# One row transfer per expert: ScalarE gathers an expert's weighted rows on partitions, GpSimd scatters 4 KB rows

## Chip, cores and metric

The kernel runs on one core of a Trainium2 chip. The metric is the device time of the whole kernel in microseconds, here the median of three runs. Below, PE is TensorE, DVE is VectorE, ACT is ScalarE, POOL is GpSimd, and SP is SyncE, which issues most loads.

## The reference

Two transformer blocks are applied to 512 tokens of width 1024, in float32. The part that matters is the mixture of experts in the first block. Each token picks 4 of 32 experts; each expert computes for its tokens a gated layer of width 1024, and the outputs, weighted, are added to the tokens' rows.

```python
SEQ, D_MODEL, N_EXPERTS, TOP_K, D_EXPERT = 512, 1024, 32, 4, 1024
def moe_ffn(h, w_router, b_router, w_gate_up, b_gate_up, w_down, b_down):
    logits = (hf @ w_router) + b_router
    top_v, top_i = lax.top_k(logits, TOP_K)
    top_w = jax.nn.softmax(top_v, axis=-1)
    ...
    def expert_block(args):
        xb, e = args
        gu = xb @ w_gate_up[e] + b_gate_up[e]
        gate = jnp.minimum(gu[:, :D_EXPERT], SWIGLU_LIMIT)
        up = jnp.clip(gu[:, D_EXPERT:], -SWIGLU_LIMIT, SWIGLU_LIMIT)
        glu = gate * jax.nn.sigmoid(SWIGLU_ALPHA * gate)
        return ((up + 1.0) * glu) @ w_down[e] + b_down[e]
    ...
    y = jnp.zeros((t + 1, d), out.dtype).at[row_tok].add(out * row_w[:, None].astype(out.dtype))
```

## The kernel before

Each engine runs its own program, and semaphores order them. The experts are taken one after the other, in a hardware loop of n1 = 31 rounds between a first and a last part; round i does gate/up of expert i + 1, then down of expert i. An expert has room for 96 rows (`CAP`, three groups of 32 slots). A row of 1024 values is held as four quarters of 256: slot s = 32 g + r of quarter j stands on partition 32 j + r, group g. So every transfer of rows moves quarter-rows of 1 KB, and the DRAM tensors h_rows and x_rows are declared as 2048 quarter-rows, where token t has the rows 4 t to 4 t + 3.

**Weights.** SP loads 12 chunks of 1 MB per expert (8 of w_gate_up in rows of 8 KB, 4 of w_down in rows of 4 KB) into a ring of 12 slots, ring_a and ring_b (L562 to L569, loop at L583). A slot is loaded again as soon as TensorE has used it (`m_used`), and TensorE waits for each chunk's own semaphore (`m_raw`).

**One round**, in the order of the data. VectorE builds the list of slots (`select`, L1531 to L1550), TensorE turns it (L1950), and `indices` (L1552 to L1564) writes idx0, the quarter-row number of each slot; idx1 and idx2 are the lists of the two experts before. It waits for the scatter of the round before, since it overwrites idx2. GpSimd gathers xg from h_rows with idx0 in three indirect transfers (`gather`, L745 to L751), VectorE transposes it into xe (`x_transpose`, L1584), and TensorE uses it in the gate/up matmuls (L1973). VectorE and ScalarE compute the activation, act_t is its transpose (L1578), and TensorE's down matmuls (L1987) leave the expert's output in PSUM banks 3 and 4. ScalarE copies it, times the slot's weight, to ye (`y_evacuate`, L1077 to L1083), and GpSimd adds it to x_rows in three indirect transfers with addition (`scatter`, L754 to L761). A slot without a token has a row number out of bounds and moves nothing. `hold` (L739) is a one-element instruction on GpSimd that keeps its indirect transfers in order.

**Who waits.** TensorE waits for m_pick, m_bias_sb, m_x (xe) and m_sum before gate/up, and for m_at (act_t) and m_y (ye copied) before down. GpSimd's order in a round is gather of expert i + 2, then scatter of expert i. VectorE's order is select, indices, swiglu, pick_row, x_transpose, act_transpose. ScalarE's is bias_evacuate, gate, y_evacuate. `link` (in `moe_vector`) makes VectorE wait for its own last result, and counts these steps per round.

**Behind the loop.** SP waits for the last scatter, then loads x from x_rows (L539). TensorE adds b_down's part (L1799), and between its third and fourth tile runs two small products that need oh_b and rel_w (L1795, L1796), which GpSimd loads after its last scatter.

Of the kernel before, what the change touches and what calls it, by code (L numbers as in the profile page):

```python
# [47 lines left out]
C_QUAD = C_OWN + P  # L48
C_EYE = C_QUAD + 1
C_ALL = C_EYE + MAXB + 1  # L50

# [4 lines left out]
def shape_constants():  # L56
# [17 lines left out]
    c[:, C_OWN:C_OWN + P] = np.arange(P)[None, :] % QUAD == p[:, None] % QUAD  # L74
    c[:, C_QUAD] = p // QUAD
    c[:, C_TOK:C_TOK + T] = P * np.arange(T)[None, :] + p[:, None] + CAP
    c[:, C_EXP:C_EXP + NE] = np.arange(NE)
# [38 lines left out]
def program(nc, A, out):  # L116
    ctx = ExitStack()
    with ctx:
# [54 lines left out]
        act_t = at("act_t", K(21), [P, GROUPS, QF])  # L173
        ye = at("ye", K(24), [P, GROUPS, QF])
        bias_gu = at("bias_gu", K(36), [3 * NE, 2 * D], BF16)
# [4 lines left out]
        row_f = at("row_f", small_i(10), [P, GROUPS])  # L180
        idx = [at(f"idx{i}", small_i(3 + i), [P, GROUPS], I32) for i in range(3)]
        n_blk = at("n_blk", small_i(6), [P, 2], I32)
# [388 lines left out]
        def moe_loads(sp):  # L571
# [30 lines left out]
            for c in range(RAW):  # L602
                sp.wait_ge(m_used, n1 * 12 + (c + 1))
                load_chunk(sp, SB, c)
            sp.wait_ge(m_scat, n1 * 48 + 64)

# [138 lines left out]
        def gather(pool, n, k):  # L745

            pool.wait_ge(m_idx, n + 1)
            pool.wait_ge(m_x, n)
            hold(pool, k)
            for g in range(GROUPS):  # L750
                pool.indirect_dma_start(xg[:, g, :], None, h_dram, bass.IndirectOffsetOnAxis(ap=idx[0][:, g:g + 1].bitcast(U32), axis=0),  # L751
                                        bounds_check=SEQ * 4 - 1, oob_is_err=False).then_inc(m_gathered, 16)

        def scatter(pool, n, k, rows):  # L754

            pool.wait_ge(m_y, n + 2)
            hold(pool, k)
            for g in range(GROUPS):
                pool.indirect_dma_start(x_dram, bass.IndirectOffsetOnAxis(ap=rows[:, g:g + 1].bitcast(U32), axis=0),  # L759
                                        ye[:, g, :], None, bounds_check=SEQ * 4 - 1,  # L760
                                        oob_is_err=False, compute_op=ALU.add).then_inc(m_scat, 16)  # L761

# [297 lines left out]
        def moe_scalar(act):  # L1060
# [16 lines left out]
            def y_evacuate(scattered, weighted, w):  # L1077
                act.wait_ge(m_scat, scattered)
                act.wait_ge(m_idx, weighted)
                for g in range(GROUPS):  # L1080
                    i = act.activation(ye[:, g, :], ps[:, 3 + g // 2, QF * (g % 2):QF * (g % 2) + QF], ACT.Copy,  # L1081
                                       scale=w[:, g:g + 1])
                i.then_inc(m_y, 1)  # L1083
# [6 lines left out]
            with act.Fori(0, n1) as i:  # L1090
# [3 lines left out]
                act.wait_ge(m_used, i * 12 + 20)  # L1094
                y_evacuate(i * 48 + 16, i + 3, slot_w)
            act.wait_ge(m_used, n1 * 12 + 12)
            y_evacuate(n1 * 48 + 16, n1 + 2, slot_s[:, 1, :])

# [422 lines left out]
        def moe_vector(dve, link_route):  # L1521
# [30 lines left out]
            def indices(n, scattered, gathered, parts=2):  # L1552
# [10 lines left out]
                link(dve.tensor_scalar(row_f[:, :], slot_s[:, 0, :], 4.0, cc(C_QUAD, 1), ALU.mult, ALU.add))  # L1563
                dve.tensor_scalar(idx[0][:, :], row_f[:, :], 4.0 * CAP, None, ALU.subtract).then_inc(m_idx, 1)  # L1564

# [50 lines left out]
            with dve.Fori(0, n1) as i:  # L1616
                base_[0] = i * 7 + done
                select(i + 2, i + 1)
                indices(i + 2, i * 48 + 16, i * 48 + 96)
                swiglu(i + 1, i * 12 + 16)  # L1620
                pick_row(i + 2, i * 12 + 9)
                x_transpose(i + 2, i * 12 + 16)
                act_transpose(i + 1, i * 12 + 20)
            assert steps[0] == 7, steps

# [466 lines left out]
```

## Time and profile before

| | |
|---|---|
| median of three runs | 2185.65 us (2185.64 to 2187.31) |
| the profiled execution's own time | 2184.85 us |
| its span, first to last instruction | 2182.8 us, mean granted TensorE clock 0.971 |
| PE busy | 2061.7 us (94%) |
| DVE, ACT, POOL busy | 863.7 us (40%), 477.2 us (22%), 360.0 us (16%) |
| moved by DMA | 520.47 MB, mean 238 GB/s |
| gate/up matmuls (L1973) | 438.9 and 253.2 us |
| down matmuls (L1987) | 335.2 us |
| ye's copies (L1081) | 96, 475 ns each |
| scatter issues (L759) | 96, 1608 ns each, 154.3 us |
| gather issues (L751) | 99, 1040 ns each, 103.0 us |

The busy time of an engine says how long it worked, not whether the kernel waited for it. Which engine or transfer sets the end is read from the waits, stage by stage. DMA shares are of 16 DMA engines: a share of 1.00 in a window of 4 us is 64 us of packets. The expert loop lies at about 437 to 1446 us of the span.

### The profile page before, as it was taken

Reading aid. Unit: us, or ns where it says so; the run is one execution under the profiler, and the core shown is the slowest. Engines: PE = TensorE matmul, PEld = TensorE weight load, DVE = VectorE, ACT = ScalarE, POOL = GpSimd, SP = SyncE. Lnnn points to the kernel's source line nnn. Section 1 sums busy time; section 2 is a strip of 40 time slices with the busy share of each in tenths; the row PEclk is TensorE's granted clock in tenths of the full one; section 3 lists DMA queues with packets and bytes.
Section 4 is the critical chain, followed back from the end, with each engine's and each line's share of the span. In section 5 each row is a group of like instructions: output and inputs, shape, how many; then the busy total and the mean of one; then the engine's idle time right before and its main releaser. Section 6 shows DMA issues by size and latency. Waiting matters only on the chain.

```text
span 2182.8 us, 41798 instructions
## 1 busy us (share of the span) xinstructions
PE 2061.7 (94%) x17356; PEld 1271.0 (58%) x17356; DVE 863.7 (40%) x1472; ACT 477.2 (22%) x752; POOL 360.0 (16%) x389
## 2 busy tenths in 40 slices
PE   6999898599999999999999999979998998999998
PEld 5888766136434544443343333337775777888887
DVE  4454434433333323333332332333655443444444
ACT  4251433000000000000000000024445723122221
POOL 1010000112232222222232222231201200000000
PEclk9999998799999999999999999979998999999999
DMA  6333113899999999999999999963111021233231
GB/s 236 113 122 128 58 39 138 343 347 404 409 407 402 411 405 405 401 410 402 401 407 400 404 406 397 401 224 107 58 58 39 1 75 61 77 103 109 77 109 45
DMA packets 157311, 520.47 MB, mean 238 GB/s; under 512 B 16412, under 2 KB 71760, under 8 KB 124400
## 3 DMA queue, kind: packets, MB, share of 16 engines
q1 hardware_dynamic: 136480, 494.96, 57.9%
q0 software_dynamic: 20784, 24.85, 4.8%
q8 instruction: 34, 0.56, 0.1%
q14 instruction: 13, 0.11, 0.0%
HBM read 509.61 MB, written 18.88 MB: 242 GB/s over the span
## 4 chain that ended last, share of the span: by engine, by line
PE 63%; DMA 6%; SPq 5%; DVE 3%; ACT 2%; issue 1%; POOL 1%; ACTq 0%; DVEq 0%; POOLq 0%
PE ps L1973 24%; PE ps L1987 11%; PE ps L392 8%; PE ps L394 8%; PE ps L393 8%; DMA ring_a<-in_w_gate_up 4%; DMA ring_a<-in_w_down 2%; SPq L569 2%; SPq L567 2%; PE ps L1882 1%; POOL rstd L466 1%; PE ps L494 1%; PE ps L1874 1%; PE ps L1892 1%; PE ps L1835 0%
## 5 line engine op out<-in xcount | busy, mean ns | idle before, releaser
L1973 PE MATMUL ps<-ring_a,xe 128*32 128x512 f32 x3912 | 438.9, 598 | 12.0 <-DVE xe L1584 10.3
L1987 PE MATMUL ps<-ring_a,act_t 128*32 128x256 f32 x6000 | 335.2, 379 | 4.9 <-DMA ring_a<-in_w_down 3.0
L1973 PEld LDWEIGHTS ps<-ring_a,xe 128*32 128x32 f32 x3912 | 129.5, 111 | 294.1 <-issue 253.0
L1987 PEld LDWEIGHTS ps<-ring_a,act_t 128*32 128x32 f32 x6000 | 209.9, 110 | 137.4 <-issue 22.7
L1973 PE MATMUL ps<-ring_b,xe 128*32 128x512 f32 x2232 | 253.2, 594 | 0.0
L392 PE MATMUL ps<-xt_hi,hi 128*128 128x512 f32 x576 | 228.3, 396 | 5.6 <-DVE xt_lo L507 4.7
L394 PE MATMUL ps<-xt_hi,lo 128*128 128x512 f32 x576 | 226.3, 393 | 0.0
L393 PE MATMUL ps<-xt_lo,hi 128*128 128x512 f32 x576 | 225.8, 392 | 0.0
L1075 ACT ACTIVATE glu<-glu 128x768 f32<-128x768 f32 x32 | 27.0, 845 | 659.7 <-DVE glu L1591 618.4
L759 POOL DMA_INDIRECT x_rows<-ye,idx x96 | 154.3, 1608 | 37.8 <-issue 37.8
L1973 PEld LDWEIGHTS ps<-ring_b,xe 128*32 128x32 f32 x2232 | 76.9, 110 | 142.7 <-issue 132.6
L392 PE MATMUL ps<-hi,xt_hi 128*128 128x512 f32 (+1 forms) x384 | 147.5, 384 | 7.4 <-DVE lo L379 5.2
L393 PE MATMUL ps<-lo,xt_hi 128*128 128x512 f32 (+1 forms) x384 | 144.7, 377 | 0.0
L394 PE MATMUL ps<-hi,xt_lo 128*128 128x512 f32 (+1 forms) x384 | 144.7, 377 | 0.0
L379 DVE TENSOR_TENSOR lo<-raw,hi 128x2048 fp32r<-128x2048 f32 x45 | 103.6, 2308 | 100.1 <-ACT hi L372 97.7
L1559 DVE COPY idx<-idx 128x3 int32<-128x3 int32 x33 | 5.6, 169 | 340.5 <-DMA x_rows<-ye,idx 333.1
L743 POOL TENSOR_TENSOR held_x<-minus_half 128x1 f32<-128x1 f32 x65 | 12.6, 193 | 714.9 <-ACT ye L1081 368.3
L392 PEld LDWEIGHTS ps<-xt_hi,hi 128*128 128x128 f32 x576 | 109.4, 190 | 29.6 <-DVE xt_lo L507 5.2
L393 PEld LDWEIGHTS ps<-xt_lo,hi 128*128 128x128 f32 x576 | 109.4, 190 | 22.9 <-issue 0.5
L394 PEld LDWEIGHTS ps<-xt_hi,lo 128*128 128x128 f32 x576 | 109.0, 189 | 23.2
L751 POOL DMA_INDIRECT xg<-h_rows,idx x99 | 103.0, 1040 | 38.8 <-issue 38.8
L372 ACT ACTIVATE hi<-raw 128x2048 fp32r<-128x2048 f32 x45 | 85.7, 1911 | 103.2 <-PE ps L394 103.2
(299 smaller groups left out, 2443.0 us busy)
## 6 DMA issues: line engine op xcount, KB each, us to landing
ring_a<-in_w_gate_up SPq DMA_DIRECT2D x163, 1024.0 KB
ring_a<-in_w_down SPq DMA_DIRECT2D x125, 1024.0 KB
ring_b<-in_w_gate_up SPq DMA_DIRECT2D x93, 1024.0 KB
raw<-in_w_in SPq DMA_DIRECT2D x20, 1024.0 KB, 7.7
raw<-in_w_gate SPq DMA_DIRECT2D x11, 1024.0 KB, 5.4
raw<-in_w_up SPq DMA_DIRECT2D x11, 1024.0 KB, 5.4
raw<-in_w_down SPq DMA_DIRECT2D x11, 1024.0 KB, 4.9
raw<-in_w_out SPq DMA_DIRECT2D x8, 1024.0 KB, 5.1
```

Of the source, the lines that this page charges most:

```text
L372: act.activation(hi[:, c % HL, :], raw[:, c % RAW, :], ACT.Copy).then_inc(S.hi_ready, 1)
L379: dve.tensor_tensor(lo[:, c % HL, :], raw[:, c % RAW, :], hi[:, c % HL, :].bitcast(F32), ALU.subtract).then_inc(S.lo_ready, 1)
L392: pe.matmul(dst_, l_hi, r_hi, start=first, stop=False)
L393: pe.matmul(dst_, l_hi, r_lo, start=False, stop=False)
L394: return pe.matmul(dst_, l_lo, r_hi, start=False, stop=last)
L567: sp.dma_start(m_slot(slot), src.squeeze(0) if len(src.shape) == 3 else src).then_inc(m_raw[slot], 16)
L569: sp.dma_start(m_slot(slot).rearrange("p (k n) -> p k n", k=2), src).then_inc(m_raw[slot], 16)
L751: pool.indirect_dma_start(xg[:, g, :], None, h_dram, bass.IndirectOffsetOnAxis(ap=idx[0][:, g:g + 1].bitcast(U32), axis=0), bounds_check=S ...
L759: pool.indirect_dma_start(x_dram, bass.IndirectOffsetOnAxis(ap=rows[:, g:g + 1].bitcast(U32), axis=0), ye[:, g, :], None, bounds_check=SEQ ...
L1075: act.activation(glu[:, :, :], glu[:, :, :], ACT.Silu, scale=ALPHA).then_inc(m_glu, 1)
L1973: last = pe.matmul(ps[QUAD * j:QUAD * j + QUAD, g, :], xe[:, g, QUAD * k:QUAD * k + QUAD], w[:, j, :, :, :], start=k == 0, stop=k == KT - 1)
L1987: last = pe.matmul(y_block(g, j), act_t[:, g, QUAD * (2 * c + h):QUAD * (2 * c + h) + QUAD], w[:, h, QF * j:QF * j + QF], start=c == 0 and ...
```

## The change

The expert's output is put together on one partition per slot. ye is now 128 x 1024: slot s on partition s, its four quarters side by side. ScalarE makes twelve copies of 32 partitions by 256 instead of three of 128 by 256, each from partitions 32 j of PSUM to partitions 32 g of ye. The scatter is one indirect transfer of 96 partitions whose rows are 4 KB, into x_rows seen as 512 rows of 1024. idx0 to idx2 hold one row number per partition; it is made from the slots' numbers by a product with a mask of the partition's own group (C_GRP, three new constant columns) and a sum, two more steps of VectorE per expert. The gather keeps its three transfers of quarter-rows and has its own list, idx_g, which isn't carried on. The semaphore counts follow: m_scat rises by 16 per expert instead of 48.

```diff
@@
+    c[:, C_GRP:C_GRP + GROUPS] = p[:, None] // QUAD == np.arange(GROUPS)[None, :]
...
-        ye = at("ye", K(24), [P, GROUPS, QF])
+        ye = at("ye", K(32), [P, D])
+        idx_g = at("idx_g", K(41.875) + 64, [P, GROUPS], I32)
+        row_g = at("row_g", K(41.875) + 32 * 11, [P, GROUPS])
+        row_1 = at("row_1", K(41.875) + 32 * 12, [P, 1])
...
-        idx = [at(f"idx{i}", small_i(3 + i), [P, GROUPS], I32) for i in range(3)]
+        idx = [at(f"idx{i}", small_i(3 + i), [P, 1], I32) for i in range(3)]
...
-            sp.wait_ge(m_scat, n1 * 48 + 64)
+            sp.wait_ge(m_scat, n1 * 16 + 32)
...
             for g in range(GROUPS):
-                pool.indirect_dma_start(xg[:, g, :], None, h_dram, bass.IndirectOffsetOnAxis(ap=idx[0][:, g:g + 1].bitcast(U32), axis=0),
+                pool.indirect_dma_start(xg[:, g, :], None, h_dram, bass.IndirectOffsetOnAxis(ap=idx_g[:, g:g + 1].bitcast(U32), axis=0),
...
-            for g in range(GROUPS):
-                pool.indirect_dma_start(x_dram, bass.IndirectOffsetOnAxis(ap=rows[:, g:g + 1].bitcast(U32), axis=0),
-                                        ye[:, g, :], None, bounds_check=SEQ * 4 - 1,
-                                        oob_is_err=False, compute_op=ALU.add).then_inc(m_scat, 16)
+            pool.indirect_dma_start(x_dram.rearrange("(s j) c -> s (j c)", j=4),
+                                    bass.IndirectOffsetOnAxis(ap=rows[0:CAP, 0:1].bitcast(U32), axis=0),
+                                    ye[0:CAP, :], None, bounds_check=SEQ - 1,
+                                    oob_is_err=False, compute_op=ALU.add).then_inc(m_scat, 16)
...
                 for g in range(GROUPS):
-                    i = act.activation(ye[:, g, :], ps[:, 3 + g // 2, QF * (g % 2):QF * (g % 2) + QF], ACT.Copy,
-                                       scale=w[:, g:g + 1])
+                    for j in range(4):
+                        quarter = slice(QUAD * j, QUAD * j + QUAD)
+                        i = act.activation(ye[QUAD * g:QUAD * g + QUAD, QF * j:QF * j + QF],
+                                           ps[quarter, 3 + g // 2, QF * (g % 2):QF * (g % 2) + QF], ACT.Copy,
+                                           scale=w[quarter, g:g + 1])
...
-                y_evacuate(i * 48 + 16, i + 3, slot_w)
+                y_evacuate(i * 16 + 16, i + 3, slot_w)
...
-                dve.tensor_scalar(idx[0][:, :], row_f[:, :], 4.0 * CAP, None, ALU.subtract).then_inc(m_idx, 1)
+                dve.tensor_scalar(idx_g[:, :], row_f[:, :], 4.0 * CAP, None, ALU.subtract)
+                link(dve.tensor_tensor(row_g[:, :], slot_s[:, 0, :], cc(C_GRP, GROUPS), ALU.mult))
+                link(dve.reduce_sum(row_1[:, :], row_g[:, :], AX.X))
+                dve.tensor_scalar(idx[0][:, :], row_1[:, :], float(CAP), None, ALU.subtract).then_inc(m_idx, 1)
...
-                base_[0] = i * 7 + done
+                base_[0] = i * 9 + done
...
-                indices(i + 2, i * 48 + 16, i * 48 + 96)
+                indices(i + 2, i * 16 + 16, i * 48 + 96)
```

## Rows read from the trace of the kernel before

**Rows 1.** Page, part 4: the chain that ended last, by engine.

```profile
PE 63%; DMA 6%; SPq 5%; DVE 3%; ACT 2%; issue 1%; POOL 1%; ACTq 0%; DVEq 0%; POOLq 0%
```

**Rows 2.** Stage table: engines' busy us, clock, DMA share, GB/s, two stretches.

```profile
503.70:1074.20 570.50, 570.50 (x7025) 251.84 (x7021) 189.21 (x450) 46.77 (x108) 149.18 (x144) 1.00 1.03 405
1106.10:1399.80 293.70, 289.08 (x3514) 112.62 (x3510) 94.96 (x225) 23.39 (x54) 74.61 (x72) 1.00 1.03 402
```

**Rows 3.** Timeline of DVE: act_t's transposes at the stretches' edges (start, duration).

```profile
503.72 0.98 DVE L1578 STREAM_TRANSPOSE act_t<-act_e 128x768 f32<-128x768 f32 x1 [2.96 <-PE ps L1987]
...
1074.20 0.98 DVE L1578 STREAM_TRANSPOSE act_t<-act_e 128x768 f32<-128x768 f32 x1 [3.51 <-PE ps L1987]
...
1399.85 0.98 DVE L1578 STREAM_TRANSPOSE act_t<-act_e 128x768 f32<-128x768 f32 x1 [4.49 <-PE ps L1987]
```

**Rows 4.** Waits of TensorE's weight loads, 1075 to 1433 us (total, times, longest).

```profile
PEld ps L1973 <- DMA ring_a<-in_w_gate_up: 24.3, 39, 1.3
PEld ps L1987 <- DMA ring_a<-in_w_down: 13.8, 28, 1.2
```

**Rows 5.** DMA queues, 501.6 to 505.6 us, then packets of 1247.6 to 1251.6.

```profile
DMA packets 428, 1.64 MB, mean 410 GB/s; under 512 B 28, under 2 KB 28, under 8 KB 428
...
q1 hardware_dynamic: 428, 1.64, 102.7%
...
DMA packets 563, 1.64 MB, mean 410 GB/s; under 512 B 172, under 2 KB 190, under 8 KB 540
```

**Rows 6.** DMA queues, 796 to 804 us; q0 holds the scatter.

```profile
DMA packets 995, 3.00 MB, mean 375 GB/s; under 512 B 193, under 2 KB 460, under 8 KB 865
...
q0 software_dynamic: 418, 0.27, 22.1%
```

**Rows 7.** DMA queues, 84 to 88 us: loads of w_k in 1 KB rows.

```profile
DMA packets 829, 0.85 MB, mean 212 GB/s; under 512 B 0, under 2 KB 829, under 8 KB 829
...
q1 hardware_dynamic: 829, 0.85, 63.8%
```

**Rows 8.** Timeline of ACT: one expert's copies to ye.

```profile
789.57 1.21 ACT L1081 ACTIVATE ye<-ps,slot_w 128x256 f32<-128x256 f32 x3 [8.62 <-PE ps L1987]
```

**Rows 9.** Timeline of POOL: that expert's first and third scatter issue.

```profile
791.75 1.63 POOL L759 DMA_INDIRECT x_rows<-ye,idx  x1 [0.61 <-issue]
...
795.58 1.56 POOL L759 DMA_INDIRECT x_rows<-ye,idx  x1 [0.30 <-issue]
```

**Rows 10.** Timeline of DVE: two steps of the index list.

```profile
806.53 0.23 DVE L1563 TENSOR_SCALAR row_f<-slot_s,const 128x3 f32<-128x3 f32 x1
806.79 0.17 DVE L1564 TENSOR_SCALAR idx<-row_f 128x3 int32<-128x3 f32 x1
```

**Rows 11.** Timeline of DVE: waits of idx and xe, and act_t's transpose.

```profile
805.99 0.17 DVE L1559 COPY idx<-idx 128x3 int32<-128x3 int32 x1 [11.30 <-DMA x_rows<-ye,idx]
...
816.76 0.98 DVE L1584 STREAM_TRANSPOSE xe<-xg 128x768 f32<-128x768 f32 x1 [2.42 <-DMA xg<-h_rows,idx]
821.11 0.98 DVE L1578 STREAM_TRANSPOSE act_t<-act_e 128x768 f32<-128x768 f32 x1 [3.36 <-PE ps L1987]
```

**Rows 12.** Timelines of all engines: the first xe, and the loop's end.

```profile
406.39 0.98 DVE L1584 STREAM_TRANSPOSE xe<-xg 128x768 f32<-128x768 f32 x1 [9.61 <-DMA xg<-h_rows,idx]
...
1444.47 1.21 ACT L1081 ACTIVATE ye<-ps,slot_s 128x256 f32<-128x256 f32 x3 [11.02 <-PE ps L1987]
...
1445.73 6.79 PE L1799 MATMUL ps<-b_dn,wT 32*128 32x512 f32 x12 [1.48 <-ACT ye L1081]
...
1446.54 1.55 POOL L759 DMA_INDIRECT x_rows<-ye,idx  x1 [0.50 <-issue]
...
1451.54 1.90 POOL L759 DMA_INDIRECT x_rows<-ye,idx  x1 [0.30 <-issue]
...
1454.58 1.77 SPq L539 DMA_DIRECT2D x<-x_rows  x4
...
1455.95 1.86 PE L1795 MATMUL ps<-oh_b,rel_w 32*4 32x512 f32 x2 [3.43 <-DMA rel_w<-in_rel_bias]
```

More of the change, by code:

```diff
@@ L48 @@
 C_QUAD = C_OWN + P
-C_EYE = C_QUAD + 1
+C_GRP = C_QUAD + 1
+C_EYE = C_GRP + GROUPS
 C_ALL = C_EYE + MAXB + 1
@@ L1094, in moe_scalar @@
                 act.wait_ge(m_used, i * 12 + 20)
-                y_evacuate(i * 48 + 16, i + 3, slot_w)
+                y_evacuate(i * 16 + 16, i + 3, slot_w)
             act.wait_ge(m_used, n1 * 12 + 12)
-            y_evacuate(n1 * 48 + 16, n1 + 2, slot_s[:, 1, :])
+            y_evacuate(n1 * 16 + 16, n1 + 2, slot_s[:, 1, :])
         def f_split_hi(act, q0, used, count, j=None):
@@ L1623, in moe_vector @@
                 act_transpose(i + 1, i * 12 + 20)
-            assert steps[0] == 7, steps
+            assert steps[0] == 9, steps
         def ffn_vector(dve):
```

## The prediction

> **What bounds the kernel now.** I read four views in this order: the chain that ended last, the stage table, the queue view of DMA in short stretches, and the timelines of one expert. The chain says TensorE for 63% of the span [rows 1], so first the question is what holds TensorE in the stage that the change touches, the loop over 32 experts (about 472 to 1433 us).
>
> The stage table splits that loop in two. From 503.7 to 1074.2 TensorE is busy in every microsecond (570.50 of 570.50 at clock 1.00); from 1106.1 to 1399.8 it is busy 289.08 of 293.70 [rows 2]. These edges are starts of act_t's transpose, one per expert [rows 3]: 18 experts lie in the first stretch, so 31.69 us each, and 9 in the second, so 32.63 us each. TensorE's own work is the same in both; the second stretch is 0.94 us per expert longer. What ended the short pauses of the weight loads there is the landing of ring_a and ring_b (24.3 and 13.8 us of weight-load waits, many hidden behind the matmuls [rows 4]); the same view of the first stretch lists no wait for a load. So there are two bounds: TensorE at 31.69 us and the DMA at 32.63 us per expert. The ring of 12 chunks is full when the loop begins, the DMA falls behind by about 0.94 us per expert, and after some 20 experts the reserve (20 x 0.94 = 19 us) is used up. The price that TensorE pays is 9 x 0.94 = 8.5 us plus about 0.2 and 0.6 us in the two experts at the edges, 9.3 us in all. The 16 DMA engines are busy 1.03 in both stretches [rows 2].
>
> Not all 16 are the bound. When the 4 KB rows of w_down come in early in the loop, all of 428 packets are under 8 KB; at such a time late in the loop, 23 of 563 are still 8 KB rows of w_gate_up, a chunk that the other engines finished before [rows 5]. A 4 KB row costs 102.7% of 64 us over 400 packets = 0.164 us, so an 8 KB row about 0.33, and 23 x 0.33 / 4 = 1.9: **about two engines lag behind the rest**, and a chunk has landed only when the last engine is done. The question for this change is therefore what it does to the busiest DMA engine, not to the mean.
>
> **The change, part by part.**
>
> (a) **The scatter's packets.** While one scatter lands (796 to 804 us) the software queue moves 418 packets, 460 - 193 = 267 of them of 1 KB, in 22.1% of 128 us = 28.3 us [rows 6]; with a share for the small ones, 0.10 us per accumulated 1 KB. A plain 1 KB row costs 63.8% of 64 us over 829 packets = 0.049 us [rows 7]. Accumulating doubles the time of a packet. An accumulated 4 KB row is not in the trace. Bounds: 0.164 us (a plain 4 KB row) and 4 x 0.101 = 0.40 us (nothing saved by the size). I take twice the plain row, 2.05 x 0.164 = 0.34 us, as the factor is measured on the same operation. Summed over the engines an expert's 64 rows (512 x 4 / 32) cost 256 x 0.101 = 25.9 us now and 64 x 0.34 = 21.8 us then, 0.26 us less per engine.
>
> (b) **Where those packets go.** Now three transfers of 128 partitions, 8 quarter-rows per engine in each; valid ones stand in the first slots, so with 64 rows two transfers are nearly full and the third nearly empty, apart from its first slots. An engine has 16 on average (1.6 us) and 24 at most (2.4 us). The laggards are above the mean; I take the middle, 20, or 2.0 us. New: one transfer of 96 partitions, six per engine. The valid rows are the first 64 or so partitions. If each engine takes six neighbours, ten or eleven engines carry 6 x 0.34 = 2.04 us and the rest next to nothing: the mean falls and **the busiest engine stays where it was**. Change 0.0 us per expert, bounds 2.04 - 2.4 = -0.4 and 6 x 0.40 - 2.0 = +0.4. I take the neighbours because it is the plain way to divide 96 by 16. Small packets are one for each row out of bounds and one completion for each engine and transfer: 384 - 256 + 48 = 176 now, 96 - 64 + 16 = 48 then. Eight fewer per engine, at some 0.01 us (what [rows 6] leave for 151 of them beside the rows: 28.3 - 267 x 0.101 = 1.3 us), are worth 0.07 us. Over the 30 experts in which the reserve counts: -2.2 us.
>
> (c) **ScalarE's copies.** Three take 1.21 us [rows 8], one each 0.37 us later than the last; twelve take 0.48 + 11 x 0.37 = 4.5 us, +3.3 us. They are 32 partitions high instead of 128, but 256 wide as before, and the trace shows no dependence on height; bounds 1.2 (none) and 5.7 us (12 x 0.475). Queued behind them are bias_evacuate and the next gate, which TensorE needs some 20 us later, and TensorE's next down projection, which waits for m_y, is 21 us away.
>
> (d) **GpSimd's issues.** From 791.75 to 797.1, 5.4 us for three [rows 9]; one takes 1.6 us (96 rows, not 128: 1.2 at best). -3.8 us. The next gather stands behind them in GpSimd's queue, but waits for the indices anyway.
>
> (e) **The indices.** row_g and row_1 are two more small VectorE steps before m_idx. Such a step takes 0.23 us with its gap to the next 0.27 [rows 10], so +0.5 us per expert (bounds 0.4 and 0.8).
>
> (c) to (e) lie on one chain: y copied, scattered, landed, indices, gather, xe. It ends when xe is transposed, at 816.76 + 0.98 = 817.7, and TensorE's down projection ends near 821.1 [rows 11]; the slack is 3.4 us. The sum is +3.3 - 3.8 + 0.5 = 0.0 before anything is gained in landing (8.9 us from the last issue's end to 805.99 [rows 9, 11]). Covered, worth nothing; uncovered it costs what exceeds 3.4 us, per expert.
>
> (f) **Start.** The first expert's indices stand before TensorE's first gate/up with no cover (xe waited for the gather until 406.39 [rows 12]): +0.5 us.
>
> (g) **End.** The last copies start at 1444.47 and end 3.3 us later. TensorE's twelve b_dn matmuls take 6.79 us from 1445.73; moved by 3.3 us they end at 1455.8, and the next one, which waited for rel_w until 1455.95, isn't moved. GpSimd's three issues (1446.54 to 1453.4) become one from 1449.8, so rel_w and x_rows (now loaded from 1454.58) come at the same time or 1 us earlier [rows 12]. 0, bounds -1.3 and +1.5 us.
>
> **Sum:** -2.2 (small packets) + 0.0 (rows) + 0.5 + 0 = -1.7 us on the profiled execution's 2184.85 us (its span is 2182.8). That execution lies 0.8 us under the median of 2185.65, so the median should be 2184.0.
>
> **Rivals.**
>
> *Rows spread evenly, or a cheaper packet* (faster). If the 64 rows fall four to an engine, the busiest has 1.5 us at most instead of 2.0; or if the 4 KB packet costs under 0.28 us, six cost under 1.7. Each is worth 0.3 us per expert or more, 30 x 0.3 = 9 us of DMA, and the 9.3 us that TensorE waits are gone, and no more, as TensorE's 31.69 us then bound: 2185.65 - 9.3 + 0.5 = 2176.9. For it: the total falls for certain. Against it: only the busiest engine counts, and the valid rows are bunched.
>
> *The first rows all on half of the engines* (slower). If the engine follows from the partition's address, as eight of the first 64 to each of eight engines, these carry 8 x 0.34 = 2.7 us instead of 2.0, +0.65 per expert. It decides from the first expert on: the reserve is drained after 12 experts instead of 20 and the DMA's period is 33.3. 30 x 0.65 = +19.5 us, plus 0.5: 2205.7. For it: the lag of two engines in [rows 5] says that even today the load of an engine is tied to slots. Against it: 96 rows are then not six per engine. The Trainium skill's DMA: Bandwidth & Descriptors (The descriptor swizzle) states for a transfer of 128 partitions that engines 0 to 7 serve partitions 0 to 63, eight each, in runs of four; carried over to 96 partitions it would be this rival. By that rule engines 0 and 8 are today's busiest, as they serve the first four slots of each quarter, and the trace's two laggards agree.
>
> *The accumulated packet costs by the byte* (slower). At 0.40 us, six are 2.4: +0.4 x 30 + 0.5 - 2 = +10.5 us, 2196. For it: no row tells whether the second read or the add sets the 0.101 us. Against it: twice the plain row fits without any such assumption.
>
> *The chain reaches TensorE* (slower). If the copies cost 5.7 and nothing is saved in GpSimd, the chain is 5 us longer and 1.6 us over its slack: +48 us. Against it: one issue of fewer rows would have to cost as much as three do now.
>
> *It does nothing measurable for another reason*, DMA being shared with the loads at the memory itself: inside the likeliest case.
>
> **How the numbers follow.** Unchanged busiest engine 0.33 (2181.5 to 2189); faster rival 0.31; eight rows on half the engines 0.18; cost by the byte 0.14; chain 0.04. The range must reach to 2205 on the upper side and to the floor of 2176.9 on the lower, less 1.5 us for the end's bound. A change under 0.2% (4.4 us) can't be told from none here. Faster by more 0.31, within 0.33, slower 0.36.
>
> **What would show it.** ye's copies: 12 per expert, about 4.5 us together. Scatter: one issue of about 1.6 us per expert, and packets of 4 KB at 0.34 us. idx at most 1 us from where it stood. Early stretch at 31.69 us per expert in every case; the number that decides is the period late in the loop and where it sets in: 32.6 from the 20th expert on by my forecast, never over 31.7 by the faster rival, 33.3 from the 12th by the slower. My forecast is wrong if the weight-load waits for ring_a vanish, or begin much earlier.

## The result, and the profile after

The changed kernel takes 2199.57 us (median of four runs, 2198.47 to 2200.61) beside 2186.22 us for the kernel before on the same chip: 1.0064 times the time of before, 95% interval 1.0049 to 1.0079, or 13 us slower. I had forecast 2184.0 us and no measurable change. The profiled execution has a span of 2198.7 us, 15.9 us more than that of before.

**The expert loop takes nearly the time of before.** First the timeline of VectorE: act_t's transposes at the edges of an early and a late stretch, beside [rows 3].

```profile
503.10 0.98 DVE L1589 STREAM_TRANSPOSE act_t<-act_e 128x768 f32<-128x768 f32 x1 [3.70 <-PE ps L1998]
...
1073.41 0.98 DVE L1589 STREAM_TRANSPOSE act_t<-act_e 128x768 f32<-128x768 f32 x1 [4.53 <-PE ps L1998]
...
1106.05 0.98 DVE L1589 STREAM_TRANSPOSE act_t<-act_e 128x768 f32<-128x768 f32 x1 [4.77 <-PE ps L1998]
...
1400.62 0.98 DVE L1589 STREAM_TRANSPOSE act_t<-act_e 128x768 f32<-128x768 f32 x1 [4.59 <-PE ps L1998]
...
1432.66 0.98 DVE L1589 STREAM_TRANSPOSE act_t<-act_e 128x768 f32<-128x768 f32 x1 [4.54 <-PE ps L1998]
```

Eighteen experts lie between the first and the second row (570.31 / 18 = 31.68 us each, before 31.69) and nine between the third and the fourth (32.73 us, before 32.63). The expert between the second and the third row already takes 32.64 us. In the kernel before, the same one ended here, so it took 31.89 us:

```profile
1106.09 0.98 DVE L1578 STREAM_TRANSPOSE act_t<-act_e 128x768 f32<-128x768 f32 x1 [3.11 <-PE ps L1987]
```

So the long period sets in some two experts earlier than before. On the other hand, the three experts between 471 and 567 us take 31.63 or 31.64 us each, where before they took 32.0 to 32.2. The loop's last act_t, at 1432.09 us before, comes 0.6 us later. The waits of the weight loads in 1075 to 1433 us answer to [rows 4]:

```profile
PEld ps L1984 <- DMA ring_a<-in_w_gate_up: 18.5, 22, 1.1
PEld ps L1998 <- DMA ring_a<-in_w_down: 15.6, 33, 1.0
```

Together 34.1 us for 38.1 before. Yet the change does what it set out to do: it makes the packets fewer. While a scatter lands (DMA queues, 796 to 804 us, as [rows 6]), the software queue moves 112 packets for 418:

```profile
DMA packets 672, 2.97 MB, mean 371 GB/s; under 512 B 86, under 2 KB 86, under 8 KB 534
...
q0 software_dynamic: 112, 0.27, 17.6%
```

0.27 MB are 66 rows of 4 KB. 17.6% of 128 us is 22.5 us, and without some 0.5 us for the 46 small ones this makes 0.33 us for an accumulated row of 4 KB.

**ScalarE and the chain to xe.** One expert's twelve copies, its scatter issue, its index steps and its xe, from the timelines of ACT, POOL and DVE (as [rows 8], [rows 9], [rows 10] and [rows 11]):

```profile
788.03 5.74 ACT L1088 ACTIVATE ye<-ps,slot_w 32x256 f32<-32x256 f32 x12 [8.25 <-PE ps L1998]
```

```profile
794.69 1.49 POOL L763 DMA_INDIRECT x_rows<-ye,idx  x1 [0.56 <-issue]
```

```profile
804.21 0.15 DVE L1567 COPY idx<-idx 128x1 int32<-128x1 int32 x1 [11.06 <-DMA x_rows<-ye,idx]
...
805.00 0.17 DVE L1572 TENSOR_SCALAR idx_g<-row_f 128x3 int32<-128x3 f32 x1
805.07 0.15 DVE L1573 TENSOR_TENSOR row_g<-slot_s,const 128x3 f32<-128x3 f32 x1
805.26 0.16 DVE L1574 TENSOR_REDUCE row<-row_g 128x1 f32<-128x3 f32 x1
805.46 0.15 DVE L1575 TENSOR_SCALAR idx<-row 128x1 int32<-128x1 f32 x1
...
815.93 0.98 DVE L1595 STREAM_TRANSPOSE xe<-xg 128x768 f32<-128x768 f32 x1 [2.93 <-DMA xg<-h_rows,idx_g]
819.79 0.98 DVE L1589 STREAM_TRANSPOSE act_t<-act_e 128x768 f32<-128x768 f32 x1 [2.88 <-PE ps L1998]
```

The copies take 5.74 us, one each 0.478 us with no overlap; the 128 x 256 copies followed each other at 0.36 us. The first index step comes 16.3 us after the act_t that the copies followed (787.88), for 16.6 before; the last one, which releases the gather, ends 0.2 us later after act_t than before (17.7 us for 17.5), as the two new steps lie between. The slack between xe and the end of the down matmuls is 2.9 us here (before 3.4), so the chain is still covered.

**The end of the loop is not covered.** The timelines of PE, ACT, POOL, SP and DVE from 1432 to 1476 us, in order of time, beside the loop's end in [rows 12]:

```profile
1432.81 5.73 ACT L1088 ACTIVATE ye<-ps,slot_w 32x256 f32<-32x256 f32 x12 [7.84 <-PE ps L1998]
...
1438.78 4.66 PE L1998 MATMUL ps<-ring_a,act_t 128*32 128x256 f32 x48 [6.19 <-ACT ye L1088]
...
1443.26 7.94 PE L1998 MATMUL ps<-ring_b,act_t 128*32 128x256 f32 x144
1451.44 5.74 ACT L1088 ACTIVATE ye<-ps,slot_s 32x256 f32<-32x256 f32 x12 [12.90 <-PE ps L1998]
...
1457.23 10.60 PE L1810 MATMUL ps<-b_dn,wT 32*128 32x512 f32 x12 [6.02 <-ACT ye L1088]
...
1463.31 1.77 SPq L544 DMA_DIRECT2D x<-x_rows  x4
...
1467.76 1.86 PE L1806 MATMUL ps<-oh_b,rel_w 32*4 32x512 f32 x2
...
1474.77 1.23 DVE L1295 TENSOR_TENSOR x<-ps,x 128x1024 f32<-128x1024 f32 x1 [6.73 <-PE ps L1810]
```

The last two experts' down projections follow each other with no gate/up between them. So the last one waits 6.19 us for the copies that free banks 3 and 4, and b_down's matmuls wait once more, 6.02 us. Before, the last set of copies started at 1444.47; now it starts at 1451.44. b_down's twelve matmuls then take 10.60 us for 6.79. Both stretches run at a lower granted clock (the mean share of TensorE's full 2.4 GHz that it was given). The stage table shows it for the last down projection and for b_down's twelve, before:

```profile
1433.60:1444.30 10.70, 10.57 (x192) 6.37 (x192) 0.00 (x0) 0.00 (x0) 4.97 (x4) 1.00 0.70 209
1445.70:1452.50 6.80, 6.77 (x12) 2.44 (x12) 4.92 (x5) 4.86 (x3) 5.54 (x4) 0.79 0.27 38
```

and after:

```profile
1438.70:1451.30 12.60, 12.43 (x192) 6.42 (x192) 0.00 (x0) 0.00 (x0) 1.68 (x2) 0.84 0.44 139
1457.20:1467.80 10.60, 10.57 (x13) 3.85 (x14) 6.58 (x9) 5.20 (x4) 2.82 (x4) 0.50 0.49 140
```

The clock falls from 1.00 to 0.84 and from 0.79 to 0.50, the lower of its two levels (1.2 GHz). The whole stretch from the loop's last act_t to the next stage, before and then after (columns as in [rows 2]):

```profile
1433.00:1472.00 39.00, 24.54 (x217) 11.42 (x218) 15.23 (x18) 13.21 (x21) 18.30 (x20) 0.71 0.56 183
```

```profile
1433.00:1484.00 51.00, 30.33 (x218) 13.03 (x219) 15.98 (x18) 22.57 (x40) 10.21 (x16) 0.66 0.45 155
```

TensorE is busy 5.8 us longer with the same number of instructions and idles 6.2 us more. The first transpose of the next stage (L494, now L499) starts at 1482.70 us for 1470.88, **11.8 us later**, of which 0.6 came out of the loop. The rest, 11.2 us, is made up of two waits that are 4.5 us longer each, of 1.9 and 3.8 us for the lower clock, and of 3.4 us less waiting for rel_w.

**A second loss lies far behind the change.** The second block's feed-forward layer is a hardware loop that the diff doesn't touch. One of its steps on VectorE, in two successive rounds; before, then after:

```profile
1863.69 1.96 DVE L1643 TENSOR_TENSOR x<-ps,x 128x512 f32<-128x512 f32 x3
...
1896.32 1.96 DVE L1643 TENSOR_TENSOR x<-ps,x 128x512 f32<-128x512 f32 x3
```

```profile
1874.27 2.08 DVE L1654 TENSOR_TENSOR x<-ps,x 128x512 f32<-128x512 f32 x3
...
1907.25 2.08 DVE L1654 TENSOR_TENSOR x<-ps,x 128x512 f32<-128x512 f32 x3
```

A round takes 32.98 us for 32.63, 0.35 us more; nine such periods are 3.1 us.

### The profile page after: what moved, and what is told of

It reads as the page before. It is cut to its first block, busy times and chain, and to the rows that moved or that the text cites. A ratio compares the mean times of both kernels' runs of the same rounds, so it can differ in the third digit from the quotient of the medians.

```text
span 2198.7 us, 42119 instructions
## 1 busy us (share of the span) xinstructions
PE 2070.3 (94%) x17356; PEld 1252.3 (57%) x17356; DVE 877.0 (40%) x1571; ACT 621.2 (28%) x1040; POOL 251.7 (11%) x325
## 4 chain that ended last, share of the span: by engine, by line
PE 59%; DMA 8%; SPq 6%; DVE 3%; ACT 2%; issue 1%; POOL 1%; ACTq 0%; DVEq 0%
PE ps L1984 21%; PE ps L1998 10%; PE ps L397 8%; PE ps L399 8%; PE ps L398 8%; DMA ring_a<-in_w_gate_up 7%; SPq L572 3%; SPq L574 3%; DMA ring_a<-in_w_down 1%; PE ps L1893 1%; POOL rstd L471 1%; PE ps L1810 1%; PE ps L499 1%; PE ps L1885 1%; PE ps L1903 1%
## 5 line engine op out<-in xcount | busy, mean ns | idle before, releaser
L1998 PEld LDWEIGHTS ps<-ring_a,act_t 128*32 128x32 f32 x6000 | 199.1, 110 | 154.1 <-issue 27.8
L1088 ACT ACTIVATE ye<-ps,slot_w 32x256 f32<-32x256 f32 x372 | 173.7, 467 | 264.9 <-PE ps L1998 260.6
L1984 PEld LDWEIGHTS ps<-ring_b,xe 128*32 128x32 f32 x2232 | 71.8, 110 | 147.5 <-issue 138.8
L1567 DVE COPY idx<-idx 128x1 int32<-128x1 int32 x33 | 5.1, 154 | 320.8 <-DMA x_rows<-ye,idx 313.5
L756 POOL DMA_INDIRECT xg<-h_rows,idx_g x99 | 100.8, 1019 | 38.6 <-issue 38.6
```

The lines of the kernel that those rows point to most:

```text
L1088: i = act.activation(ye[QUAD * g:QUAD * g + QUAD, QF * j:QF * j + QF], ps[quarter, 3 + g // 2, QF * (g % 2):QF * (g % 2) + QF], ACT.Copy, ...
L1984: last = pe.matmul(ps[QUAD * j:QUAD * j + QUAD, g, :], xe[:, g, QUAD * k:QUAD * k + QUAD], w[:, j, :, :, :], start=k == 0, stop=k == KT - 1)
L1998: last = pe.matmul(y_block(g, j), act_t[:, g, QUAD * (2 * c + h):QUAD * (2 * c + h) + QUAD], w[:, h, QF * j:QF * j + QF], start=c == 0 and ...
```

## The experiments

There are four questions: do the copies at the loop's end explain the loss there; is the busiest DMA engine the bound of the late experts; where does the 0.35 us per round come from; and why does a copy take 0.478 us. The changed kernel is called "after" below. Ratios are against the kernel before on the same chip, with their 95% intervals.

### The cost of the copies, from both sides

Before, with twelve copies per expert (the extra nine go to tiles that nobody reads at that time):

```diff
-                for g in range(GROUPS):
-                    i = act.activation(ye[:, g, :], ...
+                for k in range(12):
+                    g = k // 4
+                    to = ye[:, g, :] if k % 4 == 0 else ...
+                    i = act.activation(to, ...
```

> The kernel before, but ScalarE issues twelve copies per expert instead of three, all 128 x 256 and at the same place in its program (the nine more write their output to spare tiles and nobody reads it). Theory E (the loss is made at the loop's end): the last two sets of copies are uncovered, because the last down projection follows the last but one without a gate/up between them and waits for its copies, and b_down's matmuls wait for the last set. If copies of 128 partitions follow each other at 0.37 us, a set takes 4.5 us instead of 1.2, 3.3 us more twice over, and TensorE's clock is lower behind the longer pause: +8 to +10 us, about 2195 us, with the loop's last act_t within 1 us of the one before. If they follow at 0.48 us as in the changed kernel: +12 us, 2198. Theory D (the loss comes from the DMA load of the scatter): no more than 1 us, 2186 to 2187.

Measured: 2219.61 us, 1.0166 (1.0149 to 1.0183). At the end TensorE waited 4.95 and 4.75 us for the copies, and b_down's twelve matmuls took 10.35 us. From the last act_t to the first matmul of the next stage it took 47.1 us, for 38.8 in the kernel before and 50.0 in after: the copies' time alone brings most of the loss at the end into the kernel before.

```profile
1462.10 4.48 PE L1990 MATMUL ps<-ring_a,act_t 128*32 128x256 f32 x48 [4.95 <-ACT junk L1084]
...
1479.10 10.35 PE L1802 MATMUL ps<-b_dn,wT 32*128 32x512 f32 x12 [4.75 <-ACT junk L1084]
```

But the loop too took 33.0 us per expert from the first one on, though xe still came 0.7 to 3.1 us ahead of its need. That I hadn't expected from copies that no one waits for; it gets its own experiment below.

After, with four copies of 128 x 256, which leave out the putting together of the rows:

```diff
-                for g in range(GROUPS):
-                    for j in range(4):
-                        ...
+                for j in range(4):
+                    g = min(j, 2)
+                    i = act.activation(ye[:, QF * j:QF * j + QF], ps[:, 3 + g // 2, ...
```

> The changed kernel, but four copies of 128 partitions by 256 into the four quarters of ye (so the rows aren't put together, and what is scattered isn't the expert's output); one scatter of 96 rows of 4 KB and the index steps stay. Theory E: a set takes 1.6 us instead of 5.7, both uncovered sets shrink and the clock's loss with them: 11 to 13 us faster than the changed kernel, 2187 us, plus up to 2 us. Theory D: stays at 2199 us.

Measured: 2188.44 us, 1.0019 (1.0009 to 1.0029), 0.45% less than after's 1.0064. The waits at the end are 2.0 and 1.8 us, b_down's matmuls take 7.32 us, and the next stage starts at 1472.32 us for 1482.70, 38.2 us after the last act_t. **Four copies for twelve give back 10 us, and with them the whole loss at the end.**

### The end, put in another order

After, with the last down projection in PSUM banks 0 and 1, and b_down's tiles 2 and 3 ahead of the wait for the last copies:

```diff
-        BD_ORDER = (0, 2, 3, 1)
+        BD_ORDER = (2, 3, 0, 1)
@@
-            y_evacuate(n1 * 16 + 16, n1 + 2, slot_s[:, 1, :])
+            y_evacuate(n1 * 16 + 16, n1 + 2, slot_s[:, 1, :], 0)
@@
             pe.wait_ge(m_at, n1 + 1)
-            pe.wait_ge(m_y, n1 + 1)
+            first_bank[0] = 0
```

> The changed kernel, with the last expert's down projection put into PSUM banks 0 and 1, which are free, so that it needn't wait for the copies of the expert before, and with b_down's tiles taken in the order 2, 3, 0, 1, so that the last twelve copies run beside tiles 2 and 3. Theory E (the changed kernel loses its 12 us at the end of the loop, as TensorE waits twice for twelve copies, 6.2 and 6.0 us, and then runs at a lower clock): both waits go, the first by 6 us, the second as far as tiles 2 and 3 cover it; the b_down matmuls take 7 to 8.5 us instead of 10.6, and the kernel 2188 to 2192 us beside 2197.5 for the changed one. Rival (what is late is the scatter and the load of x behind the last copies, not TensorE): the waits go from TensorE and return at the first normalization, and the time falls by at most the 6 us of the first wait, to 2192 to 2195.

Measured: 2190.87 us, 1.0032 (1.002 to 1.0044), so 7 us off after. From PE's, ACT's and DVE's timelines:

```profile
1432.60 2.80 PE L2002 MATMUL ps<-ring_a,act_t 128*32 128x256 f32 x48 [1.18 <-DVE act_t L1589]
...
1443.10 3.70 PE L1812 MATMUL ps<-b_dn,wT 32*128 32x512 f32 x8
...
1445.94 5.72 ACT L1088 ACTIVATE ye<-ps,slot_s 32x256 f32<-32x256 f32 x12 [8.57 <-DMA x_rows<-ye,idx]
...
1451.71 3.78 PE L1812 MATMUL ps<-b_dn,wT 32*128 32x512 f32 x4 [4.92 <-ACT ye L1088]
```

The first wait is gone, b_down's twelve take 3.70 + 3.78 us, and the next stage starts at 1473.25 us, 9.4 us earlier, of which 1.2 us is the loop's (its last act_t is at 1431.49). The granted clock is 1.00 in the last down projection and in b_down's first eight matmuls (3.70 us), and 0.50 in the last four (3.78 us), which come behind a wait of 4.92 us. What ends last now is ye itself: it is one buffer, and the last copies wait for the scatter of the ones before.

### Which DMA engines carry the rows

Before, with the ranks of an expert's rows permuted, so that any number of them lies evenly on the eight runs of four partitions in each quarter; and after, the same for the sixteen runs of six partitions (96 / 16):

```diff
+    r = np.arange(CAP) % QUAD // 4 + 8 * (np.arange(CAP) // QUAD * 4 + np.arange(CAP) % 4)
+    c[:, C_SLOT:C_SLOT + CAP] = r[None, :]
```

```diff
+    r = np.arange(CAP) % 6 * 16 + np.arange(CAP) // 6
+    c[:, C_SLOT:C_SLOT + CAP] = r[None, :]
```

> The kernel before with one constant changed: the numbers of the slots are permuted, so that an expert's n tokens are spread evenly over the eight runs of four partitions in each quarter, where before they filled the slots from the first on. Same bytes, packets and instructions. Theory L (the two lagging DMA engines lag because the first slots of each quarter are theirs): the period late in the loop falls from 32.6 to 31.7 us per expert, the weight loads wait for no chunk, and the kernel gains the 9 us that it loses there: about 2177 us. Rival (they lag for another reason, or the sum over the engines is the bound): within 2 us of 2186.

> The changed kernel with the slots' numbers permuted, so that an expert's tokens are spread evenly over runs of six partitions: slot 6 b + i holds token 16 i + b. Theory L with six neighbouring rows per engine in the transfer of 96: the busiest engine's share of the scatter falls from six to four or five rows, the late period falls from 32.7 to 31.7, about 9 us faster than the changed kernel: 2190 us. If the engine followed from the partition's address, eight of the first 64 partitions to each of eight engines, the gain would be there too, but the changed kernel would have had to be drained before the 20th expert, which it wasn't. Rival (the sum over the engines is the bound): stays at 2199.

Measured: 2174.47 us, 0.9961 (0.9947 to 0.9975), and 2187.86 us, 1.0017 (1.0007 to 1.0027), 10 us off after. With runs of six the period is 31.63 us to the end; act_t comes last at 1420.18 us for 1432.66:

```profile
1072.22 0.98 DVE L1592 STREAM_TRANSPOSE act_t<-act_e 128x768 f32<-128x768 f32 x1 [4.48 <-PE ps L2001]
1103.85 0.98 DVE L1592 STREAM_TRANSPOSE act_t<-act_e 128x768 f32<-128x768 f32 x1 [4.32 <-PE ps L2001]
...
1420.18 0.98 DVE L1592 STREAM_TRANSPOSE act_t<-act_e 128x768 f32<-128x768 f32 x1 [4.52 <-PE ps L2001]
```

In both kernels the rows moved are the same as without the permutation, and the time that all packets of the software queue take in the loop (472 to 1425 us) stays the same, 7.6% of the 16 engines in the kernel before with and without it, 6.4% in after with and without it. What changes is the engine that a row falls to. So the busiest engine was the bound, in both, and not the sum. In after the late stretch's excess of 32.73 - 31.63 = 1.1 us per expert is gone entirely. In the kernel before the period is 31.63 to 31.64 us from the seventh expert on, apart from the last four experts (31.75 to 32.08 us), and the weight loads' waits for weights fall from 43.5 us to 7.0.

How much of this is the scatter's isn't separated, as the permutation moves the gather's rows too. Two accumulated rows fewer on the busiest engine would be 2 x 0.33 = 0.66 us of the 1.1.

That the transfer of 96 partitions goes by six neighbours can be read from the packets themselves. Of one scatter's 4 KB packets, the largest number in flight at a time is 7 for an expert with 41 rows, 8 for 47, 11 for 62 and 15 for 92, in after: the number of rows over six, rounded up, within one in 28 of 32 scatters. Eight engines for the first 64 rows would allow 8 for each of the first three. With the spread by sixes it is 15 or 16 in 30 of 31 scatters, whatever the number of rows.

The Trainium skill's DMA: Bandwidth & Descriptors (The descriptor swizzle) states for a transfer of 128 partitions that each engine serves runs of four partitions, dealt out over eight engines for each half of the 128. The gain in the kernel before, whose permutation goes by such runs, agrees with that.

### The feed-forward loop and 64 bytes

The three new constant columns make the constant tile longer, and the tiles behind it are rounded up to the next 64 bytes. Before with three columns that nothing reads, and after with the gap behind the constants cut from 32 to 20 bytes:

```diff
-C_ALL = C_EYE + MAXB + 1
+C_ALL = C_EYE + MAXB + 1 + 3
```

```diff
-        small = 140 * KB + 4 * C_ALL + 32
+        small = 140 * KB + 4 * C_ALL + 20
```

> The kernel before with three spare constant columns that nothing reads, so that every tile behind the constants lies 64 bytes further in SBUF, as it does in the changed kernel. It tests the second loss, the 0.34 us per round by which the second block's feed-forward loop is longer in every kernel that comes from the changed one (32.98 us a round instead of 32.64), ten rounds. Theory A (the tiles' addresses): the round takes 32.98 us here too, and the kernel 3.4 us more than the kernel before. Theory B (the length or place of the code, or the loop counters and semaphores of the changed part): the round stays at 32.64 us and the time within 1 us of the kernel before. The expert loop is the same by both.

> The changed kernel with the gap behind the constants cut from 32 to 20 bytes, so that every tile behind them lies again where it lay in the kernel before, 64 bytes lower. Nothing else is changed. Theory A: the round of the second feed-forward loop falls from 32.98 to 32.64 us, and the kernel is 3.4 us faster than the changed one, 1.0048 times the kernel before instead of 1.0064. Theory B: round and time stay at 32.98 us and 1.0064.

Measured: 2187.18 us, 1.0013 (1.0004 to 1.0022), and 2196.52 us, 1.006 (1.0046 to 1.0073). The two rounds as above, first of before with the shift, then of after without it, and the down matmuls of nine rounds in the groups by line and shape, before and then before with the shift:

```profile
1864.37 2.09 DVE L1643 TENSOR_TENSOR x<-ps,x 128x512 f32<-128x512 f32 x3
...
1897.36 2.08 DVE L1643 TENSOR_TENSOR x<-ps,x 128x512 f32<-128x512 f32 x3
```

```profile
1872.25 1.97 DVE L1654 TENSOR_TENSOR x<-ps,x 128x512 f32<-128x512 f32 x3
...
1904.89 1.97 DVE L1654 TENSOR_TENSOR x<-ps,x 128x512 f32<-128x512 f32 x3
```

```profile
L392 PE MATMUL ps<-hi,ff_hi 128*128 128x512 f32 x145 | 56.4, 389 | 0.0
```

```profile
L392 PE MATMUL ps<-hi,ff_hi 128*128 128x512 f32 x145 | 57.4, 396 | 0.0
```

32.99 us with the shift and 32.64 without it, in either kernel: **the tiles' addresses are the cause** of the longer round. The time is lost in the matmuls that read ff_hi and ff_lo (396 ns for 389, at the same clock), not in the gate and up matmuls. By time, the shift costs the kernel before 2.8 us; taking it back saves 0.04% in after, 0.9 us, less than the 3 us that its loop gains and less than the intervals can tell. So the round's gain is shown in both kernels, and the whole kernel's only in the one before. Which tile's place matters, and why, wasn't tried.

### Why a copy takes 0.478 us

After with the loops over j and g exchanged, and after with copies that stay on their own quarter, which again leave out the putting together of the rows:

```diff
-                for g in range(GROUPS):
-                    for j in range(4):
+                for j in range(4):
+                    for g in range(GROUPS):
```

```diff
+                for b in range(4):
+                    for j in range(3):
+                        i = act.activation(ye[quarter, QF * b:QF * b + QF],
+                                           ps[quarter, 3 + g // 2, ...
```

> The changed kernel with the twelve copies in another order: all three groups of one quarter, then the next quarter, so that the source partitions change three times instead of eleven times and the target partitions change with each copy. A set of twelve takes 5.74 us now, one every 0.478 us, where copies of 128 x 256 came every 0.36 us. If the change of source partitions (or a PSUM bank read by the copy before) sets it, a set takes 4.4 to 4.8 us and the end of the loop is 2 to 2.6 us earlier: 2195 us. If it is the form of the copy itself (32 partitions high, or shifted from one quarter to another), the set stays at 5.7 us and the time at that of the changed kernel, 2197.5, within 1 us.

> The changed kernel with twelve copies of 32 x 256 that stay on their own partitions: quarters 0 to 2 of PSUM to quarters 0 to 2 of ye, in four blocks of columns, so the rows are not assembled and the outputs differ. A copy comes every 0.478 us in the changed kernel, for 0.36 us with copies of 128 x 256. If the move from one quarter of the partitions to another costs the time, a set of twelve takes 4.4 us here. If it is that each copy changes the partitions it reads or writes (or their height of 32), it stays at 5.7 us, as with the order of the loops turned round. Time: 2197 us if 5.7, 2194.5 if 4.4.

Measured: 2201.6 us, 1.0074 (1.0059 to 1.009), and 2200.38 us in one run. A set of twelve stays at 5.73 us in both:

```profile
1434.42 5.72 ACT L1088 ACTIVATE ye<-ps,slot_w 32x256 f32<-32x256 f32 x12 [8.51 <-PE ps L1998]
```

```profile
786.51 5.73 ACT L1089 ACTIVATE ye<-ps,slot_w 32x256 f32<-32x256 f32 x12 [8.18 <-PE ps L1999]
```

So neither the order nor the move between quarters costs anything. Copies of 32 partitions that change their partitions from one to the next don't overlap here, those of 128 do. Height and change of partitions weren't told apart.

### What a later chain costs while it is covered

Before, with eleven more one-element instructions of GpSimd (1.64 us together) ahead of each gather:

```diff
             pool.wait_ge(m_x, n)
+            pool.wait_ge(held, k)
+            for c in range(1, 12):
+                pool.tensor_tensor(held_x[:, c:c + 1], ...
             hold(pool, k)
```

> The kernel before with eleven more one-element instructions of GpSimd ahead of each gather, some 2.8 us, and nothing else: the indices are made at the time of before, the gather is issued as late as with twelve copies of 128 x 256. Those took each expert from 31.63 to 33.0 us from the first one on, though xe was still in time. Theory G (the gather's issues beside the down matmuls slow these down): 32.8 to 33.2 us per expert from the first one on, about 35 us more, 2219 us. Theory C (the copies themselves, which hold ScalarE and read PSUM, or the later steps of VectorE): 31.63 us early and 32.6 late as before, 2184 to 2187 us.

Measured: 2199.02 us, 1.0065 (1.0049 to 1.008). The gather is issued 20.2 us after act_t for 18.4 (medians over the loop). An expert takes 32.5 us from the first one on for 31.63 (act_t from 472.49 to 1446.75 us, thirty experts), though xe comes 2.2 to 3.2 us early. I had expected 33.0, for a delay of 2.8 us. TensorE waits for no result; it is the weight loads of the down matmuls that pause more often with nothing in the profile that they wait for. From 472.3 to 1432 us: before, before with twelve copies, before with the late gather:

```profile
PEld ps L1987 <- issue: 20.0, 55, 0.7
```

```profile
PEld ps L1990 <- issue: 57.7, 143, 0.6
```

```profile
PEld ps L1990 <- issue: 42.2, 110, 0.6
```

ScalarE's part is as before here, so its copies aren't needed for most of the loss (0.85 of 1.3 us per expert). What this kernel shares with the one with twelve copies, whose gather is issued 22.2 us after act_t, is the later gather. The extra instructions on GpSimd, which only this one has, weren't tested by themselves. How the lateness reaches TensorE's weight loads isn't settled. In the changed kernel the gather is issued 18.3 us after act_t, and the loss doesn't arise.

### Versions that beat both

Before with the spread rows and the new order of the end; and after with the spread rows, that order and the old addresses.

> The kernel before with the ranks of the slots spread evenly over runs of four partitions (2174.5 us by itself), and with the last expert's down projection in PSUM banks 0 and 1 and b_down's tiles in the order 2, 3, 0, 1. By theory E the last waits of TensorE for ScalarE's copies in the kernel before, 1.7 and 1.5 us, go as well: 2171 to 2173 us. If the end is bound by the scatter and the load of x instead, the order brings nothing: 2174 to 2175.5.

> The changed kernel with all three repairs: slots spread evenly over runs of six partitions, the last down projection in PSUM banks 0 and 1 with b_down's tiles in the order 2, 3, 0, 1, and the tiles behind the constants at their old addresses. If the three losses are independent, their gains add up: 10 us (spread), 7 to 9 (order) and 3 (addresses) off the changed kernel's 2197.5 us, 2176 to 2178 us, within 3 us of the kernel before with the same spread and order (2174.8 us). If the addresses are nothing: 2179 to 2181.

Measured: 2174.8 us, 0.996 (0.9946 to 0.9973), and 2173.55 us, **0.9952 (0.9938 to 0.9965)**. The first is no faster than the spread alone (0.9961): its x is loaded behind the last scatter either way, and the second theory of its expectation held. The second beats both kernels, and is not told apart from the other spread ones. The changed kernel's three losses taken off together give 1.0064 - 0.9952 = 1.1%, some 24 us, more than the 20 to 22 us expected from their sum.

## Why the prediction was wrong

**(a) Packets**: right, 0.33 us measured for 0.34. **(b) Where they go**: right for the rows, which go to the engines six neighbours each, so that the loop keeps its length within 0.6 us although the software queue's share of the engines falls from 7.6 to 6.4%. The -2.2 us for fewer small packets didn't come: the loop ends 0.6 us later, and the late period is 32.73 us, not 0.07 below 32.63. The rival with eight rows on half of the engines asked for 33.3 us from the 12th expert on, and fell; so it does by the 11 packets in flight for 62 rows. The faster rival's condition isn't met, but its price was about right: the experiment that brings the even spread about made the kernel before 0.39%, 8.5 us, faster for the 8.8 us of that sum (2185.65 - 2176.9).

**(c) Copies**: mis-sized. I took 4.5 us from the 0.37 us spacing of copies of 128 partitions; they took 5.74, the upper bound. In the loop it is covered as I said. **(d), (e)**: right, one issue of 1.49 us, and idx ready within 0.2 us of where it was after act_t. So the chain didn't reach TensorE. **(f)**: the first xe comes at 406.49 us for 406.39, 0.1 us and not 0.5.

**(g) The end** is the step that failed. I wrote that the last copies start at 1444.47 and end 3.3 us later. They start 7.0 us later. I had looked at the last set of copies alone, but the set before it stands in TensorE's way too: the 21 us between m_y and the next down projection are those of a round with gate/up in it, and the last round has none. One row of PE's timeline of the kernel before shows it, a down matmul that already waits for ye:

```profile
1433.69 2.80 PE L1987 MATMUL ps<-ring_a,act_t 128*32 128x256 f32 x48 [1.66 <-ACT ye L1081]
```

A wait that ends by the copies grows by what they grow by, 4.5 us here (5.74 for 1.21). The cover that I named, rel_w until 1455.95, hid 3.4 us [rows 12], where the waits and the clock cost 14.7. And b_down's 6.79 us held only at the clock of before (0.79): at 0.50, behind a wait of 6.0 us, it took 10.60 us. In place of 0 (bounds -1.3 and +1.5) the end cost 11.2 us.

**What no step had**: the 64 bytes, 3.1 us. The prediction has no term for the three new columns of constants, and so none for the tiles that lie behind them.

11.2 + 3.1 + 0.6 = 14.9 of the 15.9 us between the profiled spans; the rest isn't assigned. The medians differ by 13.4 us. The time fell in the range, near its upper end, but by none of the rivals that the range was made of: that was luck, since what cost the time stood in no term.

## What to carry to other kernels

Cost an edit of a loop body in its last rounds apart from the steady ones: in a pipeline the distance between producer and consumer is another there, and what was 21 us away can be the next instruction. Where rows are bunched in the first slots, spread them over the DMA engines before making them fewer or larger: in this case that alone was worth 0.39%, and it took away nearly all of the loop's waits for DMA. And when a change moves tiles that it doesn't use, compare an untouched loop before and after.

## What the runs showed of the hardware

- An accumulated row cost 0.10 us at 1 KB [rows 6] and 0.33 us at 4 KB; plain ones 0.049 and 0.164 us [rows 5, 7]. Accumulating doubled a packet's time at both sizes.
- The indirect transfer of 96 partitions was dealt to the DMA engines as six neighbours each: 7 packets in flight for 41 rows, 11 for 62, 15 for 92. Spreading the rows by sixes took the loop's late period from 32.73 to 31.63 us.
- TensorE's granted clock was 0.50 in the twelve matmuls behind a wait of 6.0 us, and they took 10.60 us; behind a wait of 1.5 us it was 0.79, and they took 6.79 us.
- ScalarE's copies of 32 x 256 from PSUM came every 0.478 us, those of 128 x 256 every 0.36 us.
- Matmuls with the same shapes took 389 or 396 ns, by a shift of the tiles behind the constants by 64 bytes.
- With gathers issued 1.8 us later, beside the down matmuls, by extra instructions on GpSimd, an expert took 0.85 us more of TensorE, although no result came late.
